# 72 tokens instead of 64 taken out of the U products of a PEER layer, in two sets of rows, with evenly placed spreading and 16-bit lookups

**Profiler page.** One profiled execution on the slowest core, in us unless ns is written; L12 is line 12 of the kernel. 1 busy time (PEld: TensorE's weight loads), 2 busy tenths in 40 slices (PEclk: granted clock), 3 DMA queues, 4 the chain that ended last, 5 costly groups with the idle time before them and its releaser, 6 DMA issues.

```text
span 1424.1 us, 22569 instructions
## 1 busy us (share of the span) xinstructions
PE 1396.8 (98%) x8225; PEld 1227.4 (86%) x8225; DVE 1204.0 (85%) x2671; ACT 586.9 (41%) x888; POOL 774.1 (54%) x541
## 2 busy tenths in 40 slices
PE   8999999999999999999999999999999999999998
PEld 4888877788899999999999999788888888888886
DVE  5787869767899979999996797888888888898987
ACT  4433144633434434555554443443433333333333
POOL 0230100014569996655657855487876776777760
PEclk9999999999999999999999999999999999999999
DMA  9872333225369998899999979999999999999993
GB/s 376 308 276 90 119 134 102 61 74 165 98 209 330 322 318 283 297 392 388 382 404 387 396 295 359 399 413 416 418 416 369 390 410 402 407 403 406 414 401 152
DMA packets 165061, 440.82 MB, mean 310 GB/s; under 512 B 14832, under 2 KB 63728, under 8 KB 164976
## 3 DMA queue, kind: packets, MB, share of 16 engines
q1 hardware_dynamic: 74048, 195.52, 37.2%
q0 software_dynamic: 51264, 186.67, 34.1%
q10 hardware_dynamic: 39664, 57.58, 10.8%
HBM read 398.40 MB, written 41.29 MB: 309 GB/s over the span
## 4 chain that ended last, share of the span: by engine, by line
PE 74%; DVE 10%; DMA 8%; ACT 3%; POOL 2%; issue 2%; SPq 1%; another core or an unknown queue 0%; ACTq 0%; DVEq 0%; POOLq 0%
PE ps L1979 23%; PE ps L1980 23%; PE ps L1981 23%; DMA blk_raw<-u_t 5%; DVE rows L1730 2%; PE ps L2386 1%; DMA rows<-u_nat,ids 1%; DVE ws_lo L1891 1%; DMA ada_w<-w_ada 1%; ACT ws_hi L1116 1%; PE ps L2325 1%; DMA rows<-u_nat,few_row_ids 1%; POOL rows L788 1%; PE ps L1996 1%; DVE one_plain L1855 0%
## 5 line engine op out<-in xcount | busy, mean ns | idle before, releaser
L1979 PE MATMUL ps<-vs_hi,coef_hi 128*128 128x512 f32 x768 | 299.0, 389 | 2.0 <-DVE coef_lo L1936 2.0
L1980 PE MATMUL ps<-vs_lo,coef_hi 128*128 128x512 f32 x768 | 298.8, 389 | 0.0
L1981 PE MATMUL ps<-vs_hi,coef_lo 128*128 128x512 f32 x768 | 298.8, 389 | 0.0
L1979 PE MATMUL ps<-hT_hi,ws_hi 128*128 128x320 f32 (+1 forms) x832 | 275.0, 331 | 3.6 <-DVE ws_lo L1891 2.3
L1981 PE MATMUL ps<-hT_hi,ws_lo 128*128 128x320 f32 (+1 forms) x832 | 269.9, 324 | 0.0
L1980 PE MATMUL ps<-hT_lo,ws_hi 128*128 128x320 f32 (+1 forms) x832 | 269.9, 324 | 0.0
L1730 DVE CUSTOM_DVE_ANT_0 rows<-rows,ps 128x1024 f32<-128x1024 f32 x192 | 226.4, 1215 | 26.5 <-DMA rows<-u_nat,ids 15.3
L823 POOL TENSOR_TENSOR vs_lo<-blk_raw,vs_hi 128x1024 fp32r<-128x1024 f32 x60 | 144.8, 2413 | 84.1 <-DVE coef_lo L1936 83.8
L788 POOL DMA_INDIRECT rows<-u_nat,ids x128 | 144.4, 1128 | 56.4 <-DVE sp_act L1730 26.7
L1170 ACT ACTIVATE vs_hi<-blk_raw 128x1024 fp32r<-128x1024 f32 x128 | 135.0, 1055 | 92.5 <-PE ps L1981 83.1
L1979 PEld LDWEIGHTS ps<-vs_hi,coef_hi 128*128 128x128 f32 x768 | 144.1, 188 | 32.8 <-DVE coef_lo L1936 2.8
(11 more groups left out here) (359 smaller groups left out, 2695.3 us busy)
## 6 DMA issues: line engine op xcount, KB each, us to landing
blk_raw<-u_t SPq DMA_DIRECT2D x128, 512.0 KB
blk_raw<-v_nat SPq DMA_DIRECT2D x128, 512.0 KB
g_dram<-g_buf ACTq DMA_DIRECT2D x124, 160.0 KB
grp_g<-g_dram ACTq DMA_DIRECT2D x31, 640.0 KB
w_dram<-w_stage SPq DMA_DIRECT2D x32, 512.0 KB
grp_w<-w_dram ACTq DMA_DIRECT2D x31, 512.0 KB
part_w<-w_ada POOLq DMA_DIRECT2D x24, 512.0 KB, 6.0
raw<-w_in SPq DMA_DIRECT2D x20, 512.0 KB, 6.2
```

What stands on the lines that cost most here:

```text
L1979: pe.matmul(o, lh, rh, start=start, stop=False, skip_group_check=True)
L1980: pe.matmul(o, lh, rl, start=False, stop=False, skip_group_check=True)
L1981: return pe.matmul(o, ll, rh, start=False, stop=stop, skip_group_check=True)
```

**Starting point.**

- time, median of 3: 1424.89 us (1422.2 to 1427.56)
- span of the profiled execution: 1424.1 us
- TensorE busy: 1396.8 us, 98%
- VectorE busy: 1204.0 us, 85%
- ScalarE busy: 586.9 us, 41%
- GpSimd busy: 774.1 us, 54%
- moved by DMA: 440.82 MB, mean 310 GB/s

**Task.**

```python
def _peer(h, w_q, keys1, keys2, u, v):          # h (1, 512, 1024); u, v (16384, 1024)
    ...
    v1, i1 = lax.top_k(s1, PEER_TOPK)            # 16 of 128 keys, each half
    v2, i2 = lax.top_k(s2, PEER_TOPK)
    cand = (v1[..., :, None] + v2[..., None, :]).reshape(b, n, PEER_HEADS, PEER_TOPK * PEER_TOPK)
    top_v, top_i = lax.top_k(cand, PEER_TOPK)
    e1 = jnp.take_along_axis(i1, top_i // PEER_TOPK, axis=-1)
    e2 = jnp.take_along_axis(i2, top_i % PEER_TOPK, axis=-1)
    ids = e1 * PEER_N_KEYS + e2
    wts = jax.nn.softmax(top_v, axis=-1)
    ...
        ue = jnp.take(u, idx, axis=0)
        act = jnp.einsum('td,tkd->tk', hx, ue).astype(jnp.float32)
        coef = (w * jax.nn.gelu(act, approximate=False)).astype(h.dtype)
        ve = jnp.take(v, idx, axis=0)
        return jnp.einsum('tk,tkd->td', coef, ve)
```

**Modification.** 72 tokens leave the U products, which then have 312 columns. The 64 of before keep their two groups; 8 more are laid out as 16 partition groups of 8 tokens, 8 gathered rows to each, so that U rows gathered for the dense tokens go from 64 to 72. The second set has its own copy of the tokens' h, transposed again behind the first set's rows, its own diagonal and matmul, and 16 small transfers of ids. The 39 spreads of U columns' tokens are placed evenly over the 59 blocks from block 48, instead of 40 at 7 in 8 blocks, and 9 spreads in three terms follow at block 111; gathered rows are shared out evenly over the odd blocks. The lookups of the picks' keys compare and multiply in 16 bit on 2048 elements at once, instead of 32 bit on 1024 in PSUM. In the V stage the coefficients of a block are put together by four instructions instead of three. Below is the diff without tile addresses, semaphore totals and the gathers' own lines.

```diff
@@ -87,9 +87,10 @@
 TOP_ORDER = (3, 0, 1, 2)
 FIN_ORDER = (3, 0, 1, 2)

-FEW = 64
-FEW_G = P // FEW
-FEW_J = PICKS // FEW_G
+FEW_SETS = (64, 8)
+FEW = sum(FEW_SETS)
+FEW_G = tuple(P // tokens for tokens in FEW_SETS)
+FEW_J = tuple(PICKS // groups for groups in FEW_G)
 NU = ND - FEW
 TOK_STEP = 8
 STEPS = ND // TOK_STEP
@@ -97,7 +98,8 @@
 PART_A = 48
 EXP_AT = PART_A - 5
 REST_DVE = PART_A + 2
-PART_END = PART_A + FEW_STEP // 7 * 8 + FEW_STEP % 7
+PART_SPAN = 59
+PART_END = PART_A + PART_SPAN
 FEW_AT = 111

 CHUNK = 64
@@ -121,33 +123,35 @@
 W_SCALE = 2.0 ** 14


+def share(count, i, n):
+
+    return (i + 1) * count // n - i * count // n
+
+
 def spreads_after(b):

     if FEW_AT <= b < FEW_AT + STEPS - FEW_STEP:
         return FEW_STEP + b - FEW_AT
-    if not PART_A <= b < PART_END or (b - PART_A) % 8 == 7:
+    if not PART_A <= b < PART_END or share(FEW_STEP, b - PART_A, PART_SPAN) == 0:
         return None
-    return (b - PART_A) // 8 * 7 + (b - PART_A) % 8
+    return (b - PART_A + 1) * FEW_STEP // PART_SPAN - 1


 IN_QUERIES = 4
 POOL_QUERIES = 7
 SEARCH_ROWS = ((0,) * 7, (0,) * 7, (2,) * 6 + (1,), (2,) * 6 + (1,))
-SEARCH_AT = ((17, 13), (30, 13))
+SEARCH_AT = ((16, 13), (29, 13))
 EARLY_ROWS = 2
 FIRST_ROWS = sum(map(sum, SEARCH_ROWS)) + EARLY_ROWS
-FEW_FROM = FIRST_ROWS + 6
-U_ROWS = PICKS + FEW_J
-FEW_GELU, FEW_TURN, FEW_COEF = FEW_AT - 4, FEW_AT - 2, FEW_AT - 1
+FEW_GAP = 3
+FEW_FROM = (FIRST_ROWS + 6, FIRST_ROWS + 6 + FEW_J[0] + FEW_GAP)
+FEW_END = FEW_FROM[1] + FEW_J[1]
+U_ROWS = PICKS + sum(FEW_J)
+FEW_GELU, FEW_DIAG, FEW_TURN, FEW_COEF = FEW_AT - 4, FEW_AT - 3, FEW_AT - 2, FEW_AT - 1
 RES_W_AT = EB - 8
 V_ACT = 65
 V_ACT_END = 42
 MIX_V = V_ACT_END + 2
-
-
-def share(count, i, n):
-
-    return (i + 1) * count // n - i * count // n


 def expert_block(v):
@@ -163,13 +167,10 @@
         return share(V_ACT, b - EB, V_ACT_END) if b < EB + V_ACT_END else 0
     if b % 2 == 0:
         return 0
-    if b < PART_END:
-        return 3 if spreads_after(b) is None else 2
-    if spreads_after(b) is not None:
-        return 2
-    early = sum(act_rows(i) for i in range(PART_A, PART_END)) + STEPS - FEW_STEP
-    places = [i for i in range(PART_END | 1, EB, 2) if spreads_after(i) is None]
-    return share(U_ROWS - V_ACT - FIRST_ROWS - early, places.index(b), len(places))
+    places = [range(PART_A | 1, FEW_GELU, 2), range(FEW_GELU | 1, EB, 2)]
+    counts = [FEW_END - FIRST_ROWS, U_ROWS - V_ACT - FEW_END]
+    late = b >= FEW_GELU
+    return share(counts[late], places[late].index(b), len(places[late]))


 def v_rows(b):
@@ -231,23 +232,36 @@
     used += [PART_A] * EARLY_ROWS + [b for b in range(PART_A, EB + V_ACT_END) for _ in range(act_rows(b))]
     first = []
     for k in range(U_ROWS):
-        due = 13 + 6 * k // 5 if k < FIRST_ROWS else max(first[-1], used[k] - 5)
+        due = 12 + 6 * k // 5 if k < FIRST_ROWS else max(first[-1], used[k] - 5)
         behind = row_behind(k)
         first.append(due if behind is None else max(due, used[behind] + (3 if k < FIRST_ROWS else 2)))
     assert first == sorted(first)
     placed = [[k for k in range(U_ROWS) if first[k] == b] for b in range(REST_DVE)]
-    assert max(map(max, filter(None, placed))) < FEW_FROM
+    assert max(map(max, filter(None, placed))) < FEW_FROM[0]
     return placed


 def few_row(k):

-    return k - FEW_FROM if FEW_FROM <= k < FEW_FROM + FEW_J else None
+    for few, first in enumerate(FEW_FROM):
+        if first <= k < first + FEW_J[few]:
+            return few, k - first
+    return None


 def sparse_row(k):

-    return k if k < FEW_FROM else k - FEW_J
+    return k - sum(min(max(k - first, 0), FEW_J[few]) for few, first in enumerate(FEW_FROM))
+
+
+def few_column(few, j):
+
+    return few * FEW_J[0] + j
+
+
+def turned_again():
+
+    return min(b for b in range(PART_A, EB) if FIRST_ROWS + sum(map(act_rows, range(PART_A, b))) >= FEW_FROM[0] + FEW_J[0])


 C_C, C_BADA, C_NPM, C_NPF, C_POST, C_RET, C_DECP, C_DECH, C_END = 0, 16, 64, 72, 80, 96, 100, 108, 124
...
@@ -1102,7 +1124,9 @@
                 if m == 8:
                     act.wait_ge(full_hi, 3 * KC)
                     act.wait_ge(gain_done, 4)
-                    act.activation(few_h[:], full2[:, :, NU:ND].unsqueeze(2).broadcast_to([P, KC, FEW_G, FEW]), ACT.Copy)
+                    act.activation(few_h[:].rearrange("p c (g t) -> p c g t", g=FEW_G[0]),
+                                   full2[:, :, ND - FEW_SETS[0]:ND].unsqueeze(2).broadcast_to(
+                                       [P, KC, FEW_G[0], FEW_SETS[0]]), ACT.Copy)
                 if m >= 2:
                     take_q(m - 2)
                 if m >= 3:
@@ -1171,6 +1195,13 @@
                 act.wait_ge(coef_done, b + 1)
                 act.activation(coef_hi[:, b % V_RING, :], coef[:, b % 2, :], ACT.Copy).then_inc(coef_r, 1)

+            def move_ids(few, g):
+
+                tokens, picks_each = FEW_SETS[few], FEW_J[few]
+                first = P - sum(FEW_SETS[0:few + 1])
+                act.dma_start(few_row_ids[g * tokens:(g + 1) * tokens, few_column(few, 0):few_column(few, picks_each)],
+                              few_ids[first:first + tokens, g * picks_each:(g + 1) * picks_each]).then_inc(few_moved, 16)
+
             round_u(0, *unit_used(n_units - 4))
             take_q(2 * PH - 2)
             take_s(2 * PH - 3)
@@ -1194,16 +1225,15 @@
                     act.wait_ge(top_step, search_steps)
                     act.activation(picks[:, 2, :, :], picks[:, 2, :, :], ACT.Exp).then_inc(exp_done, 1)
                     act.wait_ge(ids_done, 2)
-                    for g in range(FEW_G):
-                        act.dma_start(few_row_ids[g * FEW:(g + 1) * FEW, :],
-                                      few_ids[P - FEW:P, g * FEW_J:(g + 1) * FEW_J]).then_inc(few_moved, 16)
+                    for g in range(FEW_G[0]):
+                        move_ids(0, g)
+                if EXP_AT + 2 <= b < EXP_AT + 2 + FEW_G[1]:
+                    if b == EXP_AT + 2:
+                        act.wait_ge(few_moved, 16 * FEW_G[0])
+                    move_ids(1, b - EXP_AT - 2)
                 if b == FEW_GELU:
-                    act.wait_ge(rows_used, FEW_FROM + FEW_J)
-                    act.wait_ge(iotas, 21)
-                    for g in range(FEW_G):
-                        of = slice(g * FEW, (g + 1) * FEW)
-                        last = act.activation(few_diag[of, g * FEW_J:(g + 1) * FEW_J], few_act[of, :], ACT.Gelu)
-                    last.then_inc(sp_gelu, 1)
+                    act.wait_ge(rows_used, FEW_END)
+                    act.activation(few_act[:], few_act[:], ACT.Gelu).then_inc(sp_gelu, 1)
                 if spreads_after(b) is not None:
                     take_w(spreads_after(b))
                 if b == RES_W_AT:
@@ -1723,10 +1753,11 @@
                     n = sparse_row(k)
                     with_h, act_to = wide, sp_act[:, n:n + 1]
                 else:
-                    n = few_row(k)
+                    few, j = few_row(k)
+                    n = few_column(few, j)
                     with_h, act_to = few_wide, few_act[:, n:n + 1]
-                    if n == 0:
-                        dve.wait_ge(ptr_done, 4)
+                    if j == 0:
+                        dve.wait_ge(ptr_done, 4 + few)
                 dve.tensor_tensor_reduce(rows[row_slot(k)][:], rows[row_slot(k)][:], with_h, 1.0, 0.0, ALU.mult, ALU.add,
                                          act_to).then_inc(rows_used, 1)

@@ -1751,27 +1782,30 @@
                                        ALU.logical_shift_right))
                 step(dve.tensor_tensor(cp_at[:, 0, :], cp[:], cp_at[:, 3, :], ALU.bitwise_and))
                 top_of = at_f32[:, 1, :, 0]
-                step(dve.tensor_copy(cpf[:, 0, :], cp[:]), False)
-                step(dve.tensor_copy(cpf[:, 1, :], cp_at[:, 0, :]), False)
+                step(dve.tensor_copy(cpf, cp[:]), False)
+                step(dve.tensor_copy(place[:, 1, :, :], cp_at[:, 0, :].unsqueeze(2).broadcast_to([P, PICKS, 2])), False)
                 step(dve.tensor_copy(top_of, first[:, :, 0]), False)
                 step(dve.tensor_copy(ids_of, ti[k][:]))
-                step(dve.tensor_copy(tif[:, 1, :, :], ids_of[:, 1, :, :]), False)
-                step(dve.tensor_copy(tif[:, 0, :, 0:1], ids_of[:, 0, :, 0:1]), False)
-                step(dve.tensor_tensor(tif[:, 0, :, 1:TOPK], ids_of[:, 0, :, 1:TOPK], ti[k][:, 0, :, 0:TOPK - 1],
+                step(dve.tensor_copy(place[:, 0, :, :], cpf.unsqueeze(2).broadcast_to([P, PICKS, 2])), False)
+                step(dve.tensor_copy(key_of[:, 1, :, :], ids_of[:, 1, :, :]), False)
+                step(dve.tensor_copy(key_of[:, 0, :, 0:1], ids_of[:, 0, :, 0:1]), False)
+                step(dve.tensor_tensor(key_of[:, 0, :, 1:TOPK], ids_of[:, 0, :, 1:TOPK], ti[k][:, 0, :, 0:TOPK - 1],
                                        ALU.subtract), False)
```

(161 more changed lines are left out.)

3 lines of the change are left out of this document (removed).

**Outcome.** Run time stayed within half a per cent, up by 0.33%.

The changed kernel takes 1428.5 us (median of 7 runs, 1427.76 to 1432.96) against 1423.77 us for the kernel before (7 runs): a ratio of 1.0033, 95% interval 1.0017 to 1.0048. That is slower, by less than 0.5%, and outside the forecast range.

A forecast was written before the change was run, and what follows sets the result against it. TensorE was taken to bound the kernel where the change acts; 10.2 us from narrower products, less 2 of added work, plus 2.4 and 1 of waits, less 3 of new waits, gave 8.6 us: 1416.5 us, between 1410 and 1425.

The forecast's parts named there:

- The gain per column: U products before the weights are spread: 8 columns fewer save 3.3 ns a matmul, 10.2 us over 128 blocks of 24.
- The shorter lookups: VectorE's compares and products of the lookups, now on 16 bit, lose about half their time, an estimated 16 to 20 us.
- 2.4 us wait for picks: The search ends earlier on VectorE, so the 2.4 us that TensorE waits for picks go.
- the charge for new waits, "3 us": Blocks 48 to 106 want an estimated 100 MB, or 413 GB/s, from DMA; 3 us of new waits were charged.
- buffers filled ahead: In blocks 48 to 106, buffers filled ahead carry most of the DMA demand of 413 GB/s.
- even spreading: Of the 3.5 us that TensorE waits for w_stage, placing the spreads evenly gives back 1 us.
- the sum: Forecast gain: 10.2 (columns) - 2 (added TensorE work) + 2.4 (picks) + 1 (even spreading) - 3 (new waits) = 8.6 us.
- The strongest way to the other side: Gathers at 391 GB/s make VectorE late, holding up TensorE 14 us or more: 1432 us; slower by over 0.5% got 0.06.

**Why the prediction was wrong.**

The forecast was 1416.5 us, between 1410 and 1425; the changed kernel took 1428.5 us, 1.0033 of the kernel before.

**The main cause.** The narrower products gave what they were to give, and more than that was given back in three places. With 11 of the added gathers not transferred, the gelu of the gathered rows' sums moved ahead of a late U block and the 8-column copy of the V stage left out, the kernel took 1418.66 us, 0.9944 of the kernel before, against 1.0033 with all three in: 0.89%, some 12.7 us. Gathering the 11 rows that this stretch of blocks took on is the largest part, about 6 us (0.41% and 0.43% in two comparisons, both beyond the scatter). The gelu's place and the copy together are about 7 us (0.48%, beyond the scatter). Of these the copy is about 3 us, as the length of the V stage shows too; the gelu's place has the rest, 3 to 4 us, and is not certain by itself.

**The gain per column was right, and sized a little low.** The forecast was 3.3 ns for each of 3,072 matmuls, 10.2 us. From 440 to 520 us TensorE ran 547 matmuls before and 562 after, 146.3 and 142.3 ns each, so 3.9 ns and about 12 us. At 312 columns a matmul still gets shorter with its columns.

**The shorter lookups were right.** The forecast was 16 to 20 us less on VectorE and the end of TensorE's 2.4 us wait for picks (the experts that each token chose). The groups of VectorE, 300 to 560 us, kernel before and then changed:

```profile
L1774 DVE TENSOR_REDUCE picks<-ps 128x64 f32<-128x1024 f32 x16 | 19.6, 1224 | 0.6
L1769 DVE TENSOR_TENSOR ps<-ps,row_start 128x1024 f32<-128x1024 f32 x8 | 9.9, 1232 | 0.3
L1769 DVE TENSOR_TENSOR ps<-ps,iota_k 128x1024 f32<-128x1024 f32 x8 | 9.8, 1231 | 0.2
```

```profile
L1808 DVE TENSOR_REDUCE picks<-hit 128x128 f32<-128x2048 f16 x8 | 18.3, 2286 | 0.3
L1806 DVE TENSOR_TENSOR hit<-hit,ps 128x2048 f16<-128x2048 f16 x8 | 9.8, 1221 | 0.3
L1802 DVE TENSOR_TENSOR hit<-place,ps 128x2048 f16<-128x2048 f16 x8 | 9.8, 1220 | 0.2
```

With the 19.7 us of the mask products before (16 of 1024 elements), 59.0 us became 37.9 us: 21.1 us less, a little more than forecast. Compares and products take 1.22 us for twice the elements; the reduction takes nearly as long per element as before. The Trainium skill, "VectorE: DVE Perf Modes", section "The perf-mode tier table", has tensor_reduce at single speed for every type; this trace agrees (2286 ns for 2048 elements in 16 bit, 1224 ns for 1024 in 32 bit). The wait for picks is gone.

**The step that failed is the charge for new waits, "3 us".** The forecast saw that U blocks 48 to 106 would ask for 413 GB/s, and said that buffers filled ahead would carry most of it. They did not. From 620 to 760 us DMA moved 411 GB/s at a share of 1.03, and TensorE's idle time there went from 2.2 to 5.1 us. Its waits for ScalarE to clear PSUM of a spread (the weights of 8 tokens, spread over the experts) went from 3.5 to 6.9 us; at 718 us, for one, ScalarE had stood before a U block that had not landed, with that work behind it. With 11 gathers not transferred and the same operations on VectorE the time fell to 0.9990 of before, and this idle time to 2.6 us; with the same 11 operations cut to 64 of 1024 columns and all rows gathered it stayed at 1.0033. So it is the gathers, and not VectorE's added work, that cost about 6 us. How their transfers reach TensorE is shown for single waits only: ScalarE's waits for U blocks sum to 68.5 us in the changed kernel and still to 63.6 us without the 11 gathers (36.9 us before). The 1 us that even spreading was to give back did not show, but even spreading was not tried alone.

**Two terms were not in the sum at all.** One is a chain over three engines that the second set of tokens brings: the row sums' gelu on ScalarE, then the diagonals on VectorE, then their matmul on TensorE. In the program the gelu stood behind the rounding of a U block that landed late; VectorE stood for 7.8 us and TensorE for 5.0 us, and some 16 matmuls after it ran at 260 ns instead of 142 ns, which is another 1.9 us. Moving the gelu alone gave 1.0013 (0.9995 to 1.0031), not certain by itself: the V stage started no earlier in that profile (893.0 against 892.9 us), for part of the wait moved to the low parts of U (what its rounding leaves over). Together with the copy left out it gave 0.9985, where the copy alone gave 1.0010. The other is the copy of 8 columns in each V block. The sum put it at nothing, but VectorE is about 90% busy in that stage, and without the copy the stage took 524.1 to 525.1 us instead of 526.5 to 528.3 us.

**The strongest way to the other side named the right resource, but another path and too large a price.** It put late gathers at 14 us or more and the time at 1432 us, by way of a late VectorE. But VectorE waited no longer for the dense tokens' rows than before (3.7 us from 540 to 900 us, 5.7 us before), less work on it changed nothing, and in that stage TensorE waited, besides the chain, for ScalarE's work on the spreads (6.9 us) and hardly for VectorE's low parts of U (0.7 us). The gathers were worth about 6 us, and it took the chain and the copy to reach 1428.5 us.

What stays open: no run tells the bytes of the 11 gathers from their issue on GpSimd, and the gelu's own share is not clear of the scatter. After all three edits TensorE still waits 4.5 us for spreads and 3.4 us for low parts of U, and in the changed kernel VectorE waits 3.1 us for the transposes of the second set of tokens; none of these was taken away. Whether the old placing of the spreads would suit 72 tokens better was not tried.

**What to carry to other kernels.**

When work moves from matmuls to gathered rows, add up the bytes of the stretch that must carry them, block by block, before counting the saved columns. Here the stretch already ran at a full DMA share with 391 GB/s, the estimate asked for 413, and buffers filled ahead did not save it. Then follow each new serial step through the order of every engine that it crosses: here a gelu of 0.25 us behind a wait for a load held VectorE for 7.8 us and TensorE for 5.0 us. An extra instruction of 8 columns took about 70% of the time of one of 64, and 128 of them counted on an engine that was 90% busy.

**What the runs showed of the hardware.**

- An instruction of VectorE on 16-bit data with one operand in PSUM ran at twice the 32-bit rate: 2048 elements in 1221 ns (the key products), where 1024 elements in 32 bit took 1232 ns. The 32-bit one also wrote its result to PSUM, the 16-bit one did not.
- A copy of 8 columns on VectorE was not much cheaper than one of 64. The groups of the changed kernel's V stage, 893 to 1421 us, and one block of its timeline:

```profile
L1994 DVE COPY coef<-w_stage 128x64 f32<-128x64 f32 x126 | 31.6, 251 | 0.0
L1993 DVE COPY coef<-w_stage 128x8 f32<-128x8 f32 x126 | 24.5, 195 | 0.0
```

```profile
1002.62 0.29 DVE L1993 COPY coef<-w_stage 128x8 f32<-128x8 f32 x1
1002.70 0.25 DVE L1994 COPY coef<-w_stage 128x64 f32<-128x64 f32 x1
1002.80 0.21 DVE L1995 TENSOR_TENSOR coef<-grp_g,w_stage 128x56 f32<-128x56 f32 x1
```

  The records overlap, so what counts is the time from start to start: 74 ns for 8 columns and 109 ns for 64, as means over that stage.

- After a stop of 5.0 us with TensorE busy before it, the granted clock fell: 16 matmuls at 260 ns, the lower of its two levels (1.2 GHz), then 142 ns again (2.4 GHz). After a stop of 1.9 us at 718 us it fell in the same way, for 13 matmuls. Beyond their own length the two stops cost some 1.9 and 1.5 us (16 and 13 times 260 less 142 ns). After the wait of 2.4 us for picks in the kernel before, the matmuls went on at 147 ns, with a granted clock of 1.00: a stop of that length did not always bring the lower level.
